# Side work of a down stage admitted by its VectorE time, seven row buffers, recurrence inputs loaded apart, and first rows ahead of weights

**Profile.** One profiled execution on the slowest core, in us unless ns is written; L12 is line 12 of the kernel. 1 busy time (PEld: TensorE's weight loads), 2 busy tenths in 40 slices (PEclk: granted clock), 3 DMA queues, 4 the chain that ended last, 5 costly groups with the idle time before them and its releaser, 6 DMA issues.

```text
span 5283.4 us, 61286 instructions; the slowest of 8 cores (5229.6 to 5283.4 us)
## 1 busy us (share of the span) xinstructions
PE 4770.4 (90%) x22162; PEld 2173.5 (41%) x22162; DVE 2402.4 (45%) x3502; ACT 1030.3 (20%) x1699; POOL 389.1 (7%) x740
## 2 busy tenths in 40 slices
PE   2999916899999998899987899978999999999997
PEld 1444403344444444444433444433444444444443
DVE  5555464245444534644444644445444224444223
ACT  2222201312222201222111222212222001222100
POOL 0000000000000000000000000000000000000000
PEclk9999967899999999999998999989999999999998
DMA  4665523584555998744598745595555775555675
GB/s 114 108 107 99 98 60 85 112 174 82 87 88 94 204 186 209 196 91 84 89 223 205 190 90 84 83 207 109 88 88 88 150 168 104 87 87 88 140 160 147
DMA packets 217159, 654.22 MB, mean 124 GB/s; under 512 B 37536, under 2 KB 58784, under 8 KB 216608
## 3 DMA queue, kind: packets, MB, share of 16 engines
q0 software_dynamic: 105984, 375.44, 44.1%
q1 hardware_dynamic: 110880, 274.86, 16.8%
HBM read 928.02 MB, written 97.58 MB: 194 GB/s over the span
## 4 chain that ended last, share of the span: by engine, by line
PE 77%; DMA 10%; DVE 7%; issue 3%; ACT 2%; SPq 1%; DVEq 0%; ACTq 0%; POOL 0%; POOLq 0%
PE pb L645 46%; PE pb L716 20%; PE pb L651 9%; DMA Vt<-vb_scr 3%; DMA row<-h_scr 3%; DMA row<-x 2%; DVE tmp L967 1%; DMA SW_scr<-Osb 1%; DVE res L1093 1%; DMA frow<-x 1%; DVE uT L1028 0%; DMA ring<-w_gate 0%; DVE Osb L967 0%; DVE Bp L967 0%; DVE uT L967 0%
## 5 line engine op out<-in xcount | busy, mean ns | idle before, releaser
L645 PE MATMUL pb<-uT,S 128*128 128x512 bf16 x6528 | 1517.1, 381 | 21.7 <-DVE S L967 16.7
L645 PE MATMUL pb<-uT,ring 128*128 128x512 bf16 x4896 | 1162.0, 380 | 68.6 <-DVE uT L967 40.9
L716 PE MATMUL pb<-act,ring 128*128 128x512 bf16 x5504 | 1213.7, 384 | 6.5 <-DVE res L1093 6.5
L645 PEld LDWEIGHTS pb<-uT,S 128*128 128x128 bf16 x6528 | 640.3, 98 | 802.8 <-issue 41.4
L716 PEld LDWEIGHTS pb<-act,ring 128*128 128x128 bf16 x5504 | 545.0, 99 | 670.4 <-issue 36.9
L645 PEld LDWEIGHTS pb<-uT,ring 128*128 128x128 bf16 x4896 | 479.3, 98 | 652.7 <-issue 80.4
L967 DVE TENSOR_TENSOR U<-pb,U 128x512 f32<-128x512 f32 x472 | 326.1, 691 | 564.3 <-ACT U L831 339.3
L651 PE MATMUL pb<-uT,ring 128*128 128x512 bf16 x1536 | 358.4, 387 | 12.2 <-DVE res L1093 12.2
L967 DVE TENSOR_TENSOR act<-SIL,U 128x512 bf16<-128x512 f32 x172 | 119.0, 692 | 482.3 <-ACT SIL L845 482.3
L828 ACT ACTIVATE U<-pb 128x512 f32<-128x512 f32 x204 | 121.8, 597 | 1036.6 <-PE pb L645 1036.6
L861 ACT ACTIVATE sq<-res 128x512 f32<-128x512 f32 x150 | 95.1, 634 | 1017.3 <-DVE res L1093 904.5
(11 more groups left out here) (164 smaller groups left out, 2982.2 us busy)
## 6 DMA issues: line engine op xcount, KB each, us to landing
ring<-w1gu POOLq DMA_DIRECT2D x172, 512.0 KB, 5.2
ring<-w2gu POOLq DMA_DIRECT2D x172, 512.0 KB, 5.1
h_scr<-res SPq DMA_DIRECT2D x80, 512.0 KB, 6.6
row<-h_scr SPq DMA_DIRECT2D x80, 512.0 KB, 9.0
ring<-w_gate POOLq DMA_DIRECT2D x64, 512.0 KB, 5.1
ring<-w1d POOLq DMA_DIRECT2D x64, 448.0 KB, 8.1
ring<-w2d POOLq DMA_DIRECT2D x64, 448.0 KB, 6.5
ring<-w_cv POOLq DMA_DIRECT2D x48, 512.0 KB, 9.7
```

Source lines behind the costliest of these rows:

```text
L645: ins = pe.matmul(pb[bank][:], wt[:, wofs + kk * 128:wofs + (kk + 1) * 128], uT[:, kk, q, :], start=(first and kk == 0), stop=(kk == 7), s ...
L716: ins = pe.matmul(pb[banks[h][0]][:], wt[:, q * 128:(q + 1) * 128], src[f0 + q][:, h * 512:(h + 1) * 512], start=(f0 + q == 0), stop=(last ...
```

**Starting point.**

| | value |
|---|---|
| three timed runs of the kernel before | 5260.71, 5500.77 (median), 5611.7 us |
| time of the profiled execution | 5284.97 us |
| span of it, slowest core (core 1) | 5283.4 us |
| spans of the 8 cores | 5229.6 to 5283.4 us |
| mean granted TensorE clock, core 1 | 0.958 |
| PE (TensorE) busy | 4770.4 us (90%) |
| DVE (VectorE) busy | 2402.4 us (45%) |
| ACT (ScalarE) busy | 1030.3 us (20%) |
| chain that ended last: PE / DMA / DVE / issue | 77 / 10 / 7 / 3% |
| DMA traffic | 654.22 MB, mean 124 GB/s |

**Computes.**

```python
D_MODEL, SEQ, D_FF = 2048, 2048, 5504
def _swiglu(x, w_gate, w_up, w_down):
    return (jax.nn.silu(x @ w_gate) * (x @ w_up)) @ w_down
...
h = h + 0.5 * _swiglu(_rmsnorm(h, ffn1_norm), ffn1_w_gate, ffn1_w_up, ffn1_w_down)
u = _rmsnorm(h, mix_norm)
proj = u @ w_in          # width 1024 + 3*1024 + 2*2048
v_ssm, b_gate, c_gate, val, ga_pre, gb_pre = jnp.split(proj, splits, axis=-1)
y_a = _s5_branch(v_ssm, ...)     # discretised diagonal recurrence, gelu, times a sigmoid gate
y_b = _short_conv_branch(b_gate, c_gate, val, conv_w, conv_b)   # b * conv3(c * val)
merged = jax.nn.sigmoid(ga_pre) * (y_a @ ssm_w_out) + jax.nn.sigmoid(gb_pre) * (y_b @ conv_w_out)
h = h + merged @ w_o
h = h + 0.5 * _swiglu(_rmsnorm(h, ffn2_norm), ffn2_w_gate, ffn2_w_up, ffn2_w_down)
return _rmsnorm(h, final_norm)
```

**Modification.**

- `tick(work)` now has a credit in microseconds of VectorE work: each chunk adds an allowance (5.6, 2.8, 2.7, 0.9 or 1.1 by stage), each side step takes off the number that it yields, and the generators are worked one after the other. Before, 3, 2, 3, 1 and 1 steps were taken at a chunk.
- Row buffers for a norm: seven in place of two, or eight in place of four at the output projections, whose first four rows are now loaded at the gate units 8 to 11. Loads are put in the list as buffers come free and not beside their use.
- The setup's `Osb`, `Bp` and `Isb` have two buffers each, and the TensorE step on `Bp` comes one block later.
- The recurrence's input `Vt` has a step of its own, ahead of `rload`; the scan comes one unit later; the store of v moves to a later step.
- The first gate unit, its weight sums and the second unit start earlier. The first product of a stage waits for the scaled rows, and no longer for the last of the derived sums.
- The first weight load waits until row 10 of the 16 first rows has landed.

Not shown: the same double buffering in the lists of TensorE, ScalarE and the DMA queue, and the steps of `xsquares` and `out0`, which now yield 1.0.

```diff
@@ -34,6 +34,18 @@
 FCH = [(0, 15), (15, 14), (29, 14)]
 
 
+def row_tile(q):
+
+    return q // 2 + 8 * (q % 2)
+
+
+def row_slot(s, q):
+
+    if s in (3, 4):
+        return q % 8
+    return (0, 1, 2, 3, 4, 5, 6, 0, 1, 6, 0, 1, 6, 0, 1, 0)[q]
+
+
 class Marks:
 
 
...
@@ -120,13 +133,14 @@
         self.loads.append((name, idx, n))
         return len(self.loads) - 1
 
-    def tick(self, n=1):
-        for _ in range(n):
-            for g in list(self.side):
-                try:
-                    next(g)
-                except StopIteration:
-                    self.side.remove(g)
+    def tick(self, work=1.0):
+
+        self.credit = min(self.credit + work, 2 * work)
+        while self.side and self.credit > 0:
+            try:
+                self.credit -= next(self.side[0])
+            except StopIteration:
+                self.side.pop(0)
 
     def drain(self):
         while self.side:
@@ -142,35 +156,44 @@
     def open(self, u):
         u.X, u.W, u.Y = self.bank(u.n % 2), self.bank(2 + u.n % 2), self.bank(4)
 
-    def norm(self, s):
-
+    def norm(self, s, early=0):
+
+        last = {}
+        after = {}
+        for q in range(ND):
+            slot = row_slot(s, q)
+            if slot in last:
+                after.setdefault(last[slot], []).append(q)
+            elif q >= early:
+                self.add("nload", s, row_tile(q))
+            last[slot] = q
+        yield 1.0
         for kk in range(8):
-            for t in (kk, kk + 8):
-                self.add("nload", s, t)
-                yield
-            for t in (kk, kk + 8):
-                self.add("nscale", s, t)
-                yield
+            for q in (2 * kk, 2 * kk + 1):
+                self.add("nscale", s, row_tile(q))
+                for n in after.get(q, ()):
+                    self.add("nload", s, row_tile(n))
+                yield 1.4
             self.add("nsums", s, kk)
-            yield
+            yield 1.7
 
...
@@ -219,58 +242,60 @@
 
     def setup(self):
         self.add("setup_const")
-        yield
+        yield 1.0
         self.add("setup_pow")
-        yield
+        yield 10.0
         self.add("setup_f")
-        yield
+        yield 7.0
         self.add("setup_q")
-        yield
+        yield 8.0
         self.add("setup_coef")
-        yield
-        yield
+        yield 4.0
         self.add("setup_ck")
-        yield
+        yield 5.0
         for b in range(NB):
             self.add("setup_o", b)
-            yield
+            yield 5.7
         self.add("setup_b")
-        yield
-        yield
-        for b in range(NB):
-            self.add("setup_bp", b)
-            yield
-            self.add("setup_in", b, self.bank(5), self.bank(6))
-            yield
+        yield 3.0
+        for b in range(NB + 1):
+            if b < NB:
+                self.add("setup_bp", b)
+                yield 2.9
+            if b:
+                self.add("setup_in", b - 1, self.bank(5), self.bank(6))
+                yield 0.3
         self.add("setup_sh")
-        yield
+        yield 1.0
         self.add("setup_shc")
-        yield
+        yield 1.0
         for j in range(L):
             for hf in range(2):
                 self.add("setup_t", j, hf, self.bank(5 + hf))
-            yield
+            yield 2.8
         self.add("setup_tst")
-        yield
+        yield 1.0
 
     def tables(self):
         self.add("setup_iota")
-        yield
+        yield 4.0
         for b in range(NB):
             self.add("setup_tab", b)
-            yield
-            yield
+            yield 5.0
 
     def mixer(self, c, d, s_next, ahead):
         todo = {}
         for b in range(NB):
-            ux = 7 + 3 * b
-            todo.setdefault(ux - 5, []).append(("rload", b))
+            ux = 8 + 3 * b
+            todo.setdefault(max(4, ux - 7), []).append(("vload", b))
+            todo.setdefault(ux - 4, []).append(("rload", b))
             todo.setdefault(ux, []).append(("rscan", b))
             todo.setdefault(ux + 4, []).append(("rout", b))
-            if b % 2:
-                todo.setdefault(ux + 7, []).append(("yload", b // 2))
-                todo.setdefault(ux + 10, []).append(("yact", b // 2))
+            if b % 2 == 0:
+                todo.setdefault(b + 3, []).append(("vput", b // 2))
+            else:
+                todo.setdefault(ux + 9, []).append(("yload", b // 2))
+                todo.setdefault(ux + 11, []).append(("yact", b // 2))
 
         def run(u):
             for kind, b in todo.pop(u, ()):
@@ -292,9 +317,15 @@
                     self.add("nsum", s_next, self.bank(5), self.bank(6))
                 run(u)
                 u += 1
+        def gate(i):
+            return self.unit("gate", c, 0, i, ("w_gate", 2 * i), ("w_gate", 2 * i + 1))
+
         for cb in range(8):
             for part in range(3):
                 ld = self.weight("w_cv", 3 * cb + part)
+                if (cb, part) == (7, 2):
+                    u0 = gate(0)
+                    self.add("sums", u0)
                 for h in range(2):
                     self.add("conv", c, cb, part, h, ld, self.bank(rot % 5))
                     rot += 1
@@ -311,26 +342,31 @@
             rot += 1
             return self.bank(5 + (rot - 1) % 3)
 
-        def gate(i):
-            return self.unit("gate", c, 0, i, ("w_gate", 2 * i), ("w_gate", 2 * i + 1))
-
-        u0 = gate(0)
+        u1 = gate(1)
         self.add("gates_begin", c)
-        self.add("sums", u0)
         self.open(u0)
         self.add("uA", u0)
+        self.add("sums", u1)
         self.add("uB", u0)
+        self.open(u1)
+        self.add("uA", u1)
+        self.add("uC", u0)
+        self.add("uB", u1)
         for mp in range(4):
             ld = self.weight("w_glu", mp)
             for q in range(2):
                 for h in range(2):
                     self.add("glu", c, 2 * mp + q, h, q, ld, nb())
         lo = self.weight("w_oc", 0)
+        lo1 = self.weight("w_oc", 1)
         for i in range(16):
-            if i == 0:
+            if i == 1:
+                u1, lo2 = gate(2), self.weight("w_oc", 2)
                 self.add("uC", u0)
-            else:
-                lo = lo1
+                self.add("sums", u1)
+                self.open(u1)
+                self.add("uA", u1)
+            elif i > 1:
                 if i + 1 < 16:
                     self.add("sums", u1)
                 self.add("uB", u0)
@@ -341,19 +377,17 @@
             for h, q in ((0, 0), (1, 0), (1, 1), (0, 1)):
                 self.add("branch", u0, h, q, lo, nb())
             self.add("merge", u0)
+            if i in (8, 9, 10, 11):
+
+                self.add("nload", 3 + c, row_tile(i - 8))
             if i == 0:
-                u0 = gate(1)
-                lo1 = self.weight("w_oc", 1)
-                self.add("sums", u0)
-                self.open(u0)
-                self.add("uA", u0)
-                u1, lo2 = gate(2), self.weight("w_oc", 2)
+                u0, lo = u1, lo1
             else:
-                u0, lo1 = u1, lo2
+                u0, lo = u1, lo2
                 if i + 2 < 16:
                     u1, lo2 = gate(i + 2), self.weight("w_oc", i + 2)
-        self.side.append(self.norm(3 + c))
-        self.down(d, c, "o", 3, ahead)
+        self.side.append(self.norm(3 + c, 4))
+        self.down(d, c, "o", 2.7, ahead)
 
     def build(self):
         self.add("boot")
@@ -373,12 +407,12 @@
 
         self.ff_units(0, 0)
         self.side.append(self.xsquares())
-        self.ffn(0, 0, 0, None, chain(self.setup(), self.norm(1)), 3, lambda: self.ff_units(0, 1))
-        self.ffn(0, 1, 1, 2, chain(self.tables(), self.norm(2)), 2, None)
+        self.ffn(0, 0, 0, None, chain(self.setup(), self.norm(1)), 5.6, lambda: self.ff_units(0, 1))
+        self.ffn(0, 1, 1, 2, chain(self.tables(), self.norm(2)), 2.8, None)
         self.mixer(0, 2, 3, None)
         self.mixer(1, 3, 4, lambda: self.ff_units(1, 0))
-        self.ffn(1, 0, 4, 5, self.norm(5), 1, lambda: self.ff_units(1, 1))
-        self.ffn(1, 1, 5, 6, self.out0(), 1, None)
+        self.ffn(1, 0, 4, 5, self.norm(5), 0.9, lambda: self.ff_units(1, 1))
+        self.ffn(1, 1, 5, 6, self.out0(), 1.1, None)
         self.add("tail", self.bank(5), self.bank(6))
 
 
@@ -470,7 +504,8 @@
     xacc = buf("xacc", [128, CH], F32, O_A + 37 * 2048)
     trow, _ = row("row", [128, CH], F32, O_T[0], 2)
     tres, _ = row("res", [128, CH], F32, O_T[1], 2)
-    mrow, _ = row("row", [128, CH], F32, O_A, 4)
+    trow += row("urow", [128, CH], F32, O_RING - 5 * 4096, 5)[0]
+    mrow, _ = row("row", [128, CH], F32, O_A, 8)
     mres, _ = row("res", [128, CH], F32, O_A + 32768, 4)
     fres = row("hres", [128, CH], F32, O_U, 14)[0] + row("hres", [128, CH], F32, O_S[0], 2)[0]
     accs = [buf("acc", [128, CH], F32, O_S[k]) for k in range(2)]
@@ -520,14 +555,15 @@
     (Ct,), o = row("Ct", [128, G, 2, 16], F32, base1, 1)
```

(88 more changed lines are left out.)

4 lines of the change are left out of this document (3 added, 1 removed).

**Predicted.** TensorE was taken to bound the kernel nearly everywhere, so only its stalls could be won back: 213 + 50 + 56 + 8 + 13 = 340 us off 5284.97 us gave 4945 us, range 4870 to 5070 us.

**After the run.** Faster: a run takes 2.5% less time than it did.

The kernel is faster: the ratio of its time to the time before is 0.9751, with a 95% interval from 0.9709 to 0.9793. In times that is 5130.1 and 5130.47 us against 5260.71 and 5261.78 us, some 131 us less.

What follows compares the result with a forecast made beforehand.

Steps and rivals of the forecast that it cites:

- I leave 45 us of stall and take 213 us back: First down stage: of its 257.8 us excess over the second, 45 us stay as stall and 213 us are won back.
- the 257.8 us: First down stage: excess over the second's 297.0 us, put down to the setup: TensorE waiting for Bp, then for rows.
- 242 us of admitted work against 269 us of allowance: First down stage: setup and norm want 242 us of VectorE, 48 chunks admit 269 us, so it fits, only just.
- this limit: End of first down stage: last 16 rows, 8.4 MB, crammed where a down stage already fills DMA to 0.90 at 190 GB/s.
- The mixers: 50 us: Recurrence waits 66.0 us for Vt; own loads and later scan recover about 40 us, 10 more where the clock sags.
- The output projections: 56 us: Both output projections: eight buffers and four early rows give 28 us each, though DMA is at 0.80 already.
- My row of 68.43 busy us of 100: Output projection: profile row cited for TensorE being busy 68.43 of 100 us at clock 0.85.
- Start: 8 us: Kernel start, first 50 us filled with DMA at 231 GB/s: moving 3 MB of weights out of the rows' way gives 8 us.
- Earlier gate units and first products: 13 us: Gate units and first products of stages: starting them earlier gives 13 us.

**Why the prediction was wrong, point by point.**

The direction was right and the size was not: 5130 us came where 4945 us was forecast, above the range's end of 5070 us. 340 us of gain were forecast; between the two profiles 154.5 us came on the slowest core and 145.1 us as the mean of the cores' stages, and between the best timed runs 131 us.

**The main cause of the gain.** The first down stage gave 107.1 of the 145.1 us (mean of the cores), because TensorE no longer stands for VectorE's setup: its wait on the product Bp fell from 167.6 to 40.2 us on the slowest core. VectorE has the first Bp ready hardly sooner, 188.7 us after the stage's first matmul for 192.3. But TensorE now meets that step behind 148.5 us of its own matmuls, where it met it behind 55.7 us. Two parts of the change make the gain. With the side work admitted by count again, and all else as changed, the stage took 45.8 us more; with one buffer each for Osb, Bp and Isb, 55.6 us more; with two row buffers for seven, 1.2 us more. The three add to 102.6 of the 107.1 us; each was undone alone, so how far they overlap is not shown. With the admission by count the second down stage also took 18.5 us more (317.8 us), but the kernel before has it at 297.0 us, so this is no gain over it.

**The step that failed: "I leave 45 us of stall and take 213 us back" in the first down stage.** 107.1 us came. I took all of the 257.8 us by which it was longer than the second down stage for waiting. The stretch of the stage shows two things in it that are no waiting: 33.5 us that the setup's own matmuls add, and 25.1 us by which the FFN's matmuls ran longer than 297.0 us, at a mean clock of 0.79 (7.3 of these came back). Only 191.8 us were idle (the three make 250.4; the other 7.4 us lie behind the next stage's first matmul). After the change 101.1 us still are, on the slowest core, where I had left 45, and its waits name them (3.8 us more are one wait for `shb`, a setup product of VectorE):

- 40.2 us on Bp. I had set 242 us of admitted work against 269 us of allowance and called it a fit, if only just. The timeline shows one output block of the setup at 6.2 us (one starts at 678.10, the next at 684.27) where the step yields 5.7, and VectorE's own work for an output tile at 3.8 us (696.83 to 700.66 us in the chain, short waits for ScalarE included), which is 1.3 us for each chunk and is in no yield. That makes 5.6 / 5.7 x 6.2 + 1.3 = 7.4 us of VectorE for a chunk that TensorE does in 6.2 us; over 16 chunks VectorE falls back by some 19 us. It also starts some 20 us late: the steps ahead of the first block yield 35 us, which is 39 us of TensorE's chunks, and the block began at 678.10 us, 59.6 us into the stage. The load of `Ct`, which it needs, was issued at 662.0 us, behind a residual's load that waited in the DMA queue for the store of an output tile, and landed at 673.2 us. With 43 us of VectorE work left out of those blocks, the mean wait on Bp fell from 34.9 to 9.3 us and the stage by 24.3 us.
- 29.2 us at the end, behind the 16 rows. The DMA engines were busy 1.00 of the last 60 us up to 1038.5 us, and two row buffers for seven left the stage as it was. I had named this limit, but put 45 us on all stalls together. And I had counted the rows among the stalls to be won back, where the kernel before stood only 7.4 us over them (6.5 and 0.9): this stall is new. A norm yields 37 us of VectorE work, some 7 chunks, but its rows are 8.4 MB, and their loads now begin 102 us before the stage's end in place of 159 us. With the side work admitted by count they began 174 us before it, and the stall was 0.9 us.
- 18.4 us for ScalarE's copies of Tsb (16.7 before) and 9.6 us for Kraw, which I had not counted. Four Tsb copies take 9.25 us while TensorE does a chunk of 6.2 us, and the two steps that they belong to yield 2.8 us of VectorE each.

The last two points share a cause: a cost by one engine's time does not hold back work that loads another.

The Trainium skill's page "Perfetto Trace Analysis", section "Tensor Engine Instruction (MATMUL, LD_WEIGHTS)", says that ScalarE, VectorE and GpSimd take their instructions strictly first in, first out. This case's trace agrees: TensorE ended the eighth tile at 767.0 us and stood, and VectorE took that tile out of its banks only at 807.08 us, behind the setup's instructions that were in front of it.

**The mixers: 50 us were forecast, the two lost 12.9 us together.** The waits on Vt (66.0 us on the slowest core) did vanish, as forecast; the step that failed was to take them for the limit. A wait that ended last hid others. Other waits took their place: 16.8 us on the recurrence's SW, 12.3 us on VectorE's scan, and 20.2 us on the gate weights. And one part of the change costs: the store of v stands two units later in the list, which holds its two buffers longer (ScalarE waits 114.1 us for them in both mixers, mean of the cores, and 71.7 us with the store put back). With that store put back alone the mixers took 627.6 and 615.3 us for 636.9 and 626.5 us, 20.5 us less. How the store reaches TensorE is not shown in full: its waits on SW stayed at 12 us, mean of the cores. With the whole recurrence as before on top of that, they took 626.5 and 627.0 us, about what the kernel before needs (625.8 and 624.7): loads of Vt apart and the later scan are worth some 11 us together, while 37 us of waits on Vt show in the profile of that last kernel.

**The output projections: 56 us were forecast, 41.4 came (17.0 and 24.4).** The size was a quarter too high. My row of 68.43 busy us of 100 reached 13.5 us into the next mixer. Over the whole stage of half 0 TensorE stood for 28.4 us where it had stood for 36.8, on the slowest core. VectorE's waits for rows (59.1 us) are gone there, but it now waits 52.9 us for the residual's loads, and the DMA engines are busy 0.95 for 0.89. So the rows were helped as forecast, and another load took their place in part. With the side work admitted by count the two took 133.5 and 133.3 us, so the gain does not come from the admission by time. The eight buffers and the early rows were not tried one without the other.

**Start: 8 us forecast, 11.8 came**, in the start and first units together. The later weight loads were not undone alone, so the cause is only argued. **Earlier gate units and first products: 13 us forecast.** No stage shows them: the units after a norm took 528.3 us for 527.6, and the gates wait 20.2 us for their weights where they waited 16.7 us for the sums of them. They were not undone alone, so that the one wait comes from the earlier gates is only argued.

Against the mean gain of 145.1 us, 195 us were missed: 106 in the first down stage (213 less 107.1), 63 in the mixers (50 and 12.9 lost), 15 in the output projections, and 15 in the units and the second down stage (13 forecast, 2.3 lost), less 4 that the start gave beyond its 8.

The clock shows a long wait too: while TensorE stood, from 700 to 750 us in the kernel before, the granted clock was 0.50, which is 1.2 GHz, and in the stretch of steady matmuls from 1700 to 1800 us 1.00, 2.4 GHz.

```profile
700.00:750.00 50.00, 0.00 (x0) 0.00 (x0) 34.90 (x40) 1.26 (x2) 0.00 (x0) 0.50 0.11 42
```

The Trainium skill's page "TensorE: Matmul & The Clock Gate", section "What's actually happening", has the same two levels for an idle and a busy TensorE. The trace agrees, with 0.50 and 1.00.

**What to carry to other kernels.**

Before an excess over a clean stage is booked as waiting, take the stage's engine apart line by line: the side work's own instructions and the longer matmuls at the lowered clock were 59 of 250 us here. Side work can be paced by an engine's time only if that engine's own work is in the budget and the costs are those of the trace; 7.4 us admitted for every 6.2 us becomes one long wait at the first step that crosses engines. What loads another engine or the DMA engines needs a cost of its own: rows priced by VectorE's time came too late and cost 29.2 us, where 7.4 us had stood. Where a wait in a saturated stretch is removed, look for the next in line, and at what a step moved later in a shared queue keeps occupied.

**What the runs showed of the hardware that was not expected.**

DMA engines busy all the time moved very different amounts. Between 978.5 and 1038.5 us, with norm rows, residuals and weights in flight, their share was 1.00 at 193 GB/s. In a mixer, between 1993.0 and 2013.0 us, it was 1.01 at 303 GB/s. So the busy share alone does not say how much goes through. What makes the difference was not tested.

The second setup buffers were worth 55.6 us although the chain of the kernel before has only 15 pieces of waiting for Osb stores in it, most some 2 us each and 35 us in all. With one buffer each VectorE waited 39.4 us more for these stores, and the first step on Bp came 35.2 us later: small round trips on the engine that others wait for cost nearly their full time here. The steps on Bp then took 30.9 us more from the first to the last, which fits the single buffers of Bp and Isb, and some 10 us came back at the stage's end. These shares are read from the traces; the buffers were not undone one by one.
